# Two layer norms behind an output projection: where their sums, squared deviations and low parts are computed

## The chip, the cores and the metric

One core of a Trainium2 chip runs the whole program. The metric is the device time of one execution in microseconds; the median of three executions is shown. A core has TensorE (matrix products into the PSUM banks), VectorE, ScalarE, GpSimd (called Pool) and SyncE, which only issues transfers. The engines run side by side and wait for one another by semaphores.

## The reference

One layer of a hybrid backbone over 128 context tokens and 512 latent tokens with 1024 channels. What matters here is what follows the token mixers:

```
mix = concat([att, rg, hyo]) @ w_out
x   = layer_norm(ALPHA * x + g1 * mix, ln1_g, ln1_b)
u   = layer_norm(x) * (1 + sc2) + sh2
x   = layer_norm(ALPHA * x + g2 * hier_moe(u), ln2_g, ln2_b)

layer_norm(x): mu = mean(x); var = mean((x - mu)^2); (x - mu) * rsqrt(var + 1e-5) [* g + b]
```

hier_moe picks two of 16 experts for each token from logits of u, so every row of u is needed before the experts start. All of it is float32.

## The kernel before

The 640 tokens are five row tiles of 128 (TT = 5, tile 0 is the context). A row tile has 1024 channels in the free dimension. Weights and activations of a large product are split in a high part (a copy in a shorter float type, made by ScalarE) and a low part (the rest, made by a subtraction on VectorE or Pool), and each product is three products of parts.

In the stage around the change TensorE's order is written out by hand (L1602 to L1612): for tile i it runs mix(i), the output projection of the tile, 48 products of 512 columns into two banks; then u2trans(i - 1), eight transposes of the finished rows U2 of the tile before; then logits(i - 2), 16 small products with the router's weights. Behind tile 4 there are seven filler products (dense(7), L1620), then u2trans(4) and logits(4), on which the routing depends.

VectorE's loop over the tiles (L2127 to L2154) takes each bank of mix(i) times the gate g1 (L2136), adds ALPHA times the old rows (L2138), collects statistics of each half row (L2139, L2140), waits for the square root from ScalarE (l1_std), scales the row in two passes (normalise: L1771 to L1773), collects statistics again (L2145, L2146), makes the low part of the row tile i + 2 for a later mix (rows_mixed_low, L2086), waits for the second square root and scales again into U2, counted in u2_rdy.

ScalarE's loop (L1065 to L1075) copies the transposes of tile i - 1 to SBUF (u2t_copy), takes the square root for the first norm, makes the high part of row tile i + 2 when that is tile 3 or 4 (rows_mixed_high; it also counts uth_rdy), and takes the square root for the second norm. The high and low parts of tile i lie in two buffers in turn (MTH, MTL); mix(i) waits for both (uth_rdy and utl_rdy, L1538, L1539).

Pool has one thing to do here: when U2 of a tile is ready it writes the tile to u_scr in DRAM (L724 to L726); after all five, and after the routing, it gathers token rows from there for the experts. SyncE waits for all ten banks of the mixes (L610) and then loads the first experts' weights. The first MoE work of ScalarE and VectorE (gate_up_high, gate_up_low of expert 0) follows the loops above.

The last norm of the kernel, behind the experts (L2309 to L2326 on VectorE, L1174 to L1180 on ScalarE), works in another way: the sum comes from the accumulator of the add (L2317), a small multiply makes the negative mean (L2318), ScalarE takes Square of the deviation with an accumulator (L1177) and then the square root of the mean (L1180).

Of the kernel before, what the change touches and what calls it, by code (L numbers as in the profile page):

```python
# [9 lines left out]
P = 128  # L10
D = 1024
KT = D // P
NCTX, NLAT = 128, 512
NTOK = NCTX + NLAT
TT = NTOK // P
# [8 lines left out]
ALPHA = 2.0 ** 0.25  # L24
# [37 lines left out]
def build(nc, t):  # L62
    F = mybir.dt.float32
    I32 = mybir.dt.int32
    ALU = mybir.AluOpType
    ACT = mybir.ActivationFunctionType
    AX = mybir.AxisListType
    V, S, G, T = nc.vector, nc.scalar, nc.gpsimd, nc.tensor

    ctx = ExitStack()  # L70
    with ctx:
        def sem(name):
            return ctx.enter_context(nc.semaphore(name))
# [3 lines left out]
        def split_view(name, at, *dims):  # L77

            with nc.sbuf_tensor(name + "_before", [P, at], F), \
                    nc.sbuf_tensor(name, [P, math.prod(dims)], mybir.dt.float32r) as a:  # L80
                if len(dims) == 3:
                    return a[:, :].rearrange("p (a b c) -> p a b c", a=dims[0], b=dims[1])
                return a[:, :].rearrange("p (a b) -> p a b", a=dims[0])
# [23 lines left out]
        MTH = [split_view(f"mix_high{j}", MTH_AT[j], KT, P) for j in range(3)]  # L107
        MTL = [split_view(f"mix_low{j}", MTL_AT[j], KT, P) for j in range(3)]
# [41 lines left out]
        stats = base.take(TT, 12)  # L150
        mv = base.take(TT, 2)
        rstd = base.take(TT)
        nmr = base.take(TT)
# [14 lines left out]
        MT = Region(MTAT, KT * NTOK).take(KT, NTOK)  # L168
# [87 lines left out]
        X1 = late.take(TT, D)  # L256
# [16 lines left out]
        sh2b = late.take(2, D)  # L273
        sc2b = late.take(2, D)
        l1g = late.take(D)
        l1b = late.take(D)
        g1b = late.take(2, D)
        U2 = late.take(TT, D)
# [18 lines left out]
        def col(name, i=0, rows=P):  # L297
            a = _COLS[name][0] + i
            return params[0:rows, a:a + 1]
# [31 lines left out]
        uth_rdy = sem("uth_rdy")  # L331
        utl_rdy = sem("utl_rdy")
# [51 lines left out]
        l1_var = sem("l1_var")  # L384
        l1_std = sem("l1_std")
        l1b_var = sem("l1b_var")
        half_ev = sem("half_ev")
        u2_rdy = sem("u2_rdy")
# [82 lines left out]
        def since(eng, s, v):  # L471

            if isinstance(v, int):
                if v > 0:
                    eng.wait_ge(s, v)
            else:
                eng.wait_ge(s, eng.snap(v))
# [164 lines left out]
        def _(eng):  # L642
# [78 lines left out]
                bias(g)  # L721


            for i in range(TT):  # L724
                eng.wait_ge(u2_rdy, i + 1)
                eng.dma_start(u_scr[i * P:(i + 1) * P, :], U2[:, i, :]).then_inc(scat, 16)  # L726
            eng.wait_ge(scat, 16 * TT)
            eng.wait_ge(slots_rdy, 2)
# [12 lines left out]
            with eng.Fori(0, eng.snap(np_ - 1)) as i:  # L741
                for q in range(2):
                    j = 1 - q
# [17 lines left out]
        def _(eng):  # L761
            count = {}

            def after(s, v=1):

                count[s] = count.get(s, 0) + v
                eng.wait_ge(s, count[s])
# [70 lines left out]
            for k in range(KT):  # L838
                eng.wait_ge(ut_mm, k + 1)
                S.activation(UTF[:, k, NCTX:NTOK], ut_lat_bank[k][:, :], ACT.Identity,  # L840
                             scale=modc[:, 2 * (8 + k) + 1:2 * (8 + k) + 2], bias=modc[:, 2 * k + 1:2 * k + 2]
# [47 lines left out]
            for m in range(22):  # L889
# [26 lines left out]
                else:  # L916
                    dst, c, sc = (QT, m - 10, 0.125) if m < 14 else (KTt, m - 14, 1.0)
# [48 lines left out]
            for j in range(2):  # L966
                eng.wait_ge(s_read, 4 * (j + 1))
                eng.wait_ge(rg_fin, 1)
                for hp in range(4):
                    u = 4 * j + hp  # L970
                    S.activation(PRc[:, u, :], B[2 - j][:, hp * P:(hp + 1) * P], ACT.Exp, bias=soft[:, 0, u:u + 1],
                                 accum_out=soft[:, 1, u:u + 1]).then_inc(p_rdy, 1)
# [37 lines left out]
            def rows_mixed_high(i):  # L1010

                if i >= 3:
                    eng.wait_ge(mix_mm, 2 * (i - 1))
                S.activation(MTH[1 + (i - 1) % 2 if i else 0], MT[:, :, i * P:(i + 1) * P], ACT.Copy).then_inc(uth_rdy, 1)

            for p in range(4, 20 + 1):
                for j in range(2 if p < 20 else 0):
                    u = 2 * p + j
                    eng.wait_ge(s_read, u + 1)
                    if p >= 6:  # L1020
                        eng.wait_ge(pt_mm, 2 * (p - 2) + j + 1)
                    S.activation(PR[p % 2][:, j, :], TS[p % 2][:, j, :], ACT.Exp, scale=-1.0, bias=soft[:, 0, u:u + 1],
                                 accum_out=soft[:, 1, u:u + 1]).then_inc(p_rdy, 1)
# [27 lines left out]
            def u2t_copy(i):  # L1051
                for b in range(2):
                    eng.wait_ge(u2t_mm, 2 * i + b + 1)
                    S.activation(U2T[:, 4 * b:4 * b + 4, i * P:(i + 1) * P],
                                 B[4 + b][:, :].rearrange("p (a b) -> p a b", a=4), ACT.Copy).then_inc(u2t_ev, 1)
                    after(u2t_ev)

            def gate_up_high(n, j, s, c):

                since(eng, gu_mm, n - 1)  # L1060
                if c % 2 == 0:
                    since(eng, wgu_in[c // 2][s], 16 * (n // 3 + 1) if isinstance(n, int) else (n - NE - j) * 8 + 16 * 6)
                S.activation(WGH[j][c], raw_gu[s][:, c, :, :], ACT.Copy).then_inc(wgh_rdy, 1)  # L1063

            for i in range(TT):  # L1065
                if i:
                    u2t_copy(i - 1)
                eng.wait_ge(l1_var, i + 1)
                S.activation(rstd[:, i:i + 1], mv[:, i, 1:2], ACT.Sqrt, bias=col("eps")).then_inc(l1_std, 1)
                after(l1_std)  # L1070
                if i + 2 in (3, 4):
                    rows_mixed_high(i + 2)
                eng.wait_ge(l1b_var, i + 1)
                S.activation(rstd[:, i:i + 1], mv[:, i, 1:2], ACT.Sqrt, bias=col("eps")).then_inc(l1_std, 1)
                after(l1_std)  # L1075
            for c in range(2):
                gate_up_high(0, 0, 0, c)
            u2t_copy(4)
            for c in range(2, 4):
                gate_up_high(0, 0, 0, c)  # L1080
# [54 lines left out]
            for c in range(4):  # L1135
                gate_up_high(1, 1, 1, c)
# [591 lines left out]
        def _(eng):  # L1728
            count = {}

            def after(s, v=1):

                count[s] = count.get(s, 0) + v
                eng.wait_ge(s, count[s])

            def step(ins):
                ins.then_inc(dv, 1)
                after(dv)

            tt_, ts_, stt = V.tensor_tensor, V.tensor_scalar, V.scalar_tensor_tensor  # L1740
# [28 lines left out]
            def normalise(dst, x, i, gain, bias):  # L1769

                step(V.reciprocal(rstd[:, i:i + 1], rstd[:, i:i + 1]))  # L1771
                step(stt(dst, x, mv[:, i, 0:1], gain, ALU.subtract, ALU.mult))
                return stt(dst, dst, rstd[:, i:i + 1], bias, ALU.mult, ALU.add)  # L1773
# [156 lines left out]
            for m in range(18):  # L1930
# [34 lines left out]
                if m < 6:  # L1965
# [5 lines left out]
                    half = 2 + NCTX + 256  # L1971
# [56 lines left out]
            for o in range(2):  # L2028
# [3 lines left out]
                for ft in range(5):  # L2032
                    eng.wait_ge(z_mm, 5 * o + ft + 1)
                    ya, yb, za, zb = ycols(ft)
                    a, b = B[3 + ft][:, 0:NHY], B[3 + ft][:, NHY:2 * NHY]
# [50 lines left out]
            def rows_mixed_low(i):  # L2086

                eng.wait_ge(uth_rdy, KT + i + 1)
                j = 1 + (i - 1) % 2 if i else 0
                tt_(MTL[j], MT[:, :, i * P:(i + 1) * P], MTH[j].bitcast(F), ALU.subtract).then_inc(utl_rdy, 1)  # L2090
# [33 lines left out]
                out_low(3, c)  # L2124
            rows_mixed_low(1)

            for i in range(TT):  # L2127
                c = 0 if i == 0 else 1
                eng.wait_ge(ld_x[i], 32)
                if i == 0:  # L2130
                    eng.wait_ge(ld_g1, 64)
                for b in range(2):
                    eng.wait_ge(mix_mm, 2 * i + b + 1)
                    half = slice(512 * b, 512 * (b + 1))

                    tt_(U2[:, i, half], B[2 * (i % 2) + b][:, :], g1b[:, c, half], ALU.mult).then_inc(mix_ev, 1)  # L2136
                    after(mix_ev)
                    step(stt(X1[:, i, half], X1[:, i, half], ALPHA, U2[:, i, half], ALU.mult, ALU.add))  # L2138
                    step(V.bn_stats(stats[:, i, 6 * b:6 * b + 6], X1[:, i, half]))  # L2139
                V.bn_aggr(mv[:, i, :], stats[:, i, :]).then_inc(l1_var, 1)  # L2140
                after(l1_var)
                eng.wait_ge(l1_std, 2 * i + 1)
                step(normalise(X1[:, i, :], X1[:, i, :], i, l1g, l1b))
                for b in range(2):
                    step(V.bn_stats(stats[:, i, 6 * b:6 * b + 6], X1[:, i, 512 * b:512 * (b + 1)]))  # L2145
                V.bn_aggr(mv[:, i, :], stats[:, i, :]).then_inc(l1b_var, 1)  # L2146
                after(l1b_var)
                if i + 2 < TT:
                    rows_mixed_low(i + 2)
                eng.wait_ge(l1_std, 2 * i + 2)  # L2150
                if i == 0:
                    eng.wait_ge(ld_late, 16 * 4)
                normalise(U2[:, i, :], X1[:, i, :], i, sc2b[:, c, :], sh2b[:, c, :]).then_inc(u2_rdy, 1)
                after(u2_rdy)  # L2154


# [314 lines left out]
```

## Time and profile before

| | us |
|---|---|
| three runs | 713.08, 706.84, 709.79 |
| median | 709.79 |
| span of the profiled execution | 706.5 |
| own time of the profiled execution | not listed; the lowest of the runs is 706.84 |
| TensorE busy | 658.6 |
| VectorE busy | 480.9 |
| ScalarE busy | 309.0 |
| Pool busy | 134.9 |

The span runs from the first to the last instruction of one profiled execution. Busy times are sums over the whole span. Times of rows below are microseconds from the start of the span. PE is TensorE, PEld its weight loads, DVE VectorE, ACT ScalarE, POOL GpSimd. In a row of the order of time the columns are start, duration, engine, line, operation, output and inputs, shape and count, and in brackets the idle time before it with what ended it.

### The profile page before, as it was taken

How to read it: one execution, taken by the hardware profiler on the slowest of the kernel's cores; microseconds unless marked ns; L12 is line 12 of the kernel's file. 1: busy time of each engine (PE TensorE's matmuls, PEld its weight loads, DVE VectorE, ACT ScalarE, POOL GpSimd, SP SyncE). 2: the span in 40 equal slices, each digit the busy share in tenths (PEclk: the TensorE clock that was granted, in tenths of full speed). 3: DMA queues.
4: the chain of work that ended last, by engine and by line, in shares of the span. 5: the costliest groups of instructions: out<-in, count | busy, mean ns of one | idle time of the engine just before them, and what ended most of it. 6: DMA issues, size and time to landing. Idle time of an engine off the chain costs nothing.

```text
span 706.5 us, 9443 instructions
## 1 busy us (share of the span) xinstructions
PE 658.6 (93%) x3416; PEld 492.3 (70%) x3416; DVE 480.9 (68%) x765; ACT 309.0 (44%) x505; POOL 134.9 (19%) x112
## 2 busy tenths in 40 slices
PE   7898999999999898998999999889999999999990
PEld 2236999999999555587887784466776677766440
DVE  5937687619936636568759987757676777756177
ACT  2836222334455420277731114135656565645231
POOL 0002332446522152314100000111101110000220
PEclk9999999999999999998999999899999999999995
DMA  9880732424312987289142029658999999988462
GB/s 307 347 296 9 281 90 90 128 73 155 93 59 83 308 320 298 90 251 309 56 150 89 31 99 417 261 181 324 420 423 424 420 417 425 352 319 307 141 244 119
DMA packets 38448, 162.63 MB, mean 230 GB/s; under 512 B 4225, under 2 KB 13825, under 8 KB 25603
## 3 DMA queue, kind: packets, MB, share of 16 engines
q1 hardware_dynamic: 26088, 111.72, 43.5%
q10 hardware_dynamic: 7338, 32.09, 11.5%
q0 software_dynamic: 4976, 18.22, 6.8%
q8 instruction: 27, 0.44, 0.2%
q14 instruction: 19, 0.15, 0.1%
HBM read 140.23 MB, written 21.01 MB: 228 GB/s over the span
## 4 chain that ended last, share of the span: by engine, by line
PE 70%; DVE 16%; DMA 5%; ACT 4%; issue 3%; ACTq 0%; POOL 0%; DVEq 0%; SPq 0%; POOLq 0%
PE bank L1656 13%; PE bank L1352 11%; PE bank L1353 11%; PE bank L1677 7%; PE bank L1547 4%; DMA arena<-in_w_mod 3%; PE bank L1190 2%; PE bank L1449 2%; DMA arena<-in_moe_w_gu 2%; PE bank L1617 2%; PE bank L1645 2%; PE bank L1519 2%; PE bank L1403 2%; PE bank L1721 2%; PE bank L1257 2%
## 5 line engine op out<-in xcount | busy, mean ns | idle before, releaser
L2175 DVE TENSOR_TENSOR gate_up_low<-arena,gate_up_high 128x1024 fp32r<-128x1024 f32 x80 | 94.3, 1221 | 49.6 <-ACT gate_up_high L1063 46.6
L1063 ACT ACTIVATE gate_up_high<-arena 128x1024 fp32r<-128x1024 f32 x80 | 80.0, 1054 | 8.5 <-DMA arena<-in_moe_w_gu 8.4
L669 POOL TENSOR_TENSOR w_low<-arena,w_high 128x1024 fp32r<-128x1024 f32 x22 | 53.6, 2438 | 151.0 <-ACT w_high L791 151.0
L1677 PE MATMUL bank<-arena 128*128 128x512 f32 x152 | 68.5, 593 | 0.8 <-ACT arena L1107 0.7
L1656 PE MATMUL bank<-gate_up_high,xt_high 128*128 128x512 f32 x152 | 61.0, 401 | 2.3 <-DVE xt_low L2261 2.3
L791 ACT ACTIVATE w_high<-arena 128x1024 fp32r<-128x1024 f32 x22 | 23.2, 1058 | 85.3 <-PE bank L1353 74.9
L1656 PE MATMUL bank<-gate_up_high,xt_low 128*128 128x512 f32 x152 | 59.4, 390 | 0.0
L1656 PE MATMUL bank<-gate_up_low,xt_high 128*128 128x512 f32 x152 | 59.3, 390 | 0.0
L1352 PE MATMUL bank<-u_high,w_high 128*128 128x320 f32 x176 | 56.0, 318 | 0.6 <-DVE u_low L1853 0.5
L1353 PE MATMUL bank<-u_high,w_low 128*128 128x320 f32 x176 | 54.4, 309 | 0.0
L1352 PE MATMUL bank<-u_low,w_high 128*128 128x320 f32 x176 | 54.4, 309 | 0.0
L1352 PE MATMUL bank<-u_high,w_low 128*128 128x320 f32 x176 | 54.4, 309 | 0.0
L1353 PE MATMUL bank<-u_low,w_high 128*128 128x320 f32 x176 | 54.4, 309 | 0.0
L1353 PE MATMUL bank<-u_high,w_high 128*128 128x320 f32 x176 | 54.4, 309 | 0.0
L1677 PEld LDWEIGHTS bank<-arena 128*128 128x128 f32 x152 | 27.4, 190 | 28.6 <-issue 28.6
L732 POOL DMA_INDIRECT arena<-u_scr,tokens x17 | 16.6, 979 | 152.2 <-PE bank L1645 128.9
L1656 PEld LDWEIGHTS bank<-gate_up_high,xt_high 128*128 128x128 f32 x152 | 28.7, 189 | 9.2 <-DVE xt_low L2261 2.3
L1352 PEld LDWEIGHTS bank<-u_high,w_high 128*128 128x128 f32 x176 | 33.1, 188 | 2.3 <-DVE u_low L1853 1.6
L1353 PEld LDWEIGHTS bank<-u_high,w_high 128*128 128x128 f32 x176 | 33.1, 188 | 0.0
L1352 PEld LDWEIGHTS bank<-u_high,w_low 128*128 128x128 f32 x176 | 33.0, 188 | 0.0
L1352 PEld LDWEIGHTS bank<-u_low,w_high 128*128 128x128 f32 x176 | 33.0, 188 | 0.0
L1353 PEld LDWEIGHTS bank<-u_low,w_high 128*128 128x128 f32 x176 | 33.0, 188 | 0.0
(339 smaller groups left out, 1399.5 us busy)
## 6 DMA issues: line engine op xcount, KB each, us to landing
arena<-in_moe_w_gu SPq DMA_DIRECT2D x40, 1024.0 KB, 8.3
arena<-in_w_mod SPq DMA_DIRECT2D x24, 1024.0 KB, 7.1
arena<-in_moe_w_down ACTq DMA_DIRECT2D x13, 1024.0 KB, 9.1
arena<-in_w_in SPq DMA_DIRECT2D x11, 1024.0 KB, 5.8
y_scr<-arena ACTq DMA_DIRECT2D x19, 512.0 KB, 6.1
arena<-in_moe_w_down SPq DMA_DIRECT2D x6, 1024.0 KB, 8.5
arena<-in_x SPq DMA_DIRECT2D x10, 512.0 KB, 8.2
y_scr<-arena SPq DMA_DIRECT2D x10, 512.0 KB, 6.9
```

What stands on the lines that cost most here:

```text
L669: G.tensor_tensor(WL[s_][:, :, w], ring[s_][:, :, w], WH[m % 2].bitcast(F), ALU.subtract).then_inc(wl_rdy, 1)
L732: eng.indirect_dma_start(xg[j], None, u_scr, bass.IndirectOffsetOnAxis(ap=which, axis=0)).then_inc(xg_in[j], 16)
L791: S.activation(WH[m % 2], ring[(m // 2) % 2][:, :, (m % 2) * P:(m % 2 + 1) * P], ACT.Copy).then_inc(wh_rdy, 1)
L1063: S.activation(WGH[j][c], raw_gu[s][:, c, :, :], ACT.Copy).then_inc(wgh_rdy, 1)
L1190: last = mm(bank[32 * g:32 * g + 32, :], cond32[k], w[:, 512 * g:512 * (g + 1)], start=(k == 0), stop=(k == KT - 1))
L1257: last = mm(bank[:, :], TAPS[q][:, 2 * odd + a, ft * P:(ft + 1) * P], src[:, 1 + 2 * odd + a, :], start=(a == 0), stop=(a == 1))
L1352: mm(B[1 + m % 2][:, 0:HALF], w, u[k][:, HALF:NTOK], start=first, stop=end)
L1353: last = mm(B[3 + m % 2][:, 0:HALF], w, u[k][:, 0:HALF], start=first, stop=end)
L1547: last = mm(B[2 * (i % 2) + b][:, :], x[j][:, k, :], w[p][c][:, k % 2, :], start=(k == 0 and q == 0), stop=(k == KT - 1 and q == 2))
L1656: last = mm(B[j][:, :], x[j][:, k, :], w[k // 2][:, k % 2, :], start=(k == 0 and q == 0), stop=(k == KT - 1 and q == 2))
L1677: last = mm(B[4 + b][:, :], hT[j][:, k, :], raw_dn[s][:, k, b * 512:(b + 1) * 512], start=(k == 0), stop=(k == 1))
L2175: tt_(WGL[s][c], raw_gu[s][:, c, :, :], WGH[j][c].bitcast(F), ALU.subtract).then_inc(wgl_rdy, 1)
```

## The change

Both norms of the loop take their sum from the accumulator of a pass that VectorE makes anyway. The add now covers the whole row in one instruction behind both evacuations; the second pass of the first scaling accumulates too. VectorE then computes the negative mean (centre) and signals ScalarE, which takes Square of the row with the negative mean as bias and an accumulated output, and then the square root of the mean (deviation). Square writes its elements to U2, whose content is no longer needed or not yet made at that time. The low parts of row tiles 2, 3 and 4 move from VectorE to Pool: tile 2 ahead of the loop over u_scr, tiles 3 and 4 in that loop between the wait for U2 of tile 0 or 1 and its write. Buffers and TensorE's order stay as they are.

```diff
@@ gpsimd
+            def rows_mixed_low(i):
+
+                eng.wait_ge(uth_rdy, KT + i + 1)
+                eng.wait_ge(utl_rdy, KT + i)
+                j = 1 + (i - 1) % 2
+                G.tensor_tensor(MTL[j], MT[:, :, i * P:(i + 1) * P], MTH[j].bitcast(F), ALU.subtract).then_inc(utl_rdy, 1)
+
+            rows_mixed_low(2)
             for i in range(TT):
                 eng.wait_ge(u2_rdy, i + 1)
+                if i < 2:
+                    rows_mixed_low(i + 3)
                 eng.dma_start(u_scr[i * P:(i + 1) * P, :], U2[:, i, :]).then_inc(scat, 16)
@@ scalar
+            def deviation(i):
+
+                step(S.activation(U2[:, i, :], X1[:, i, :], ACT.Square, bias=nmr[:, i:i + 1], accum_out=mv[:, i, 1:2]))
+                S.activation(rstd[:, i:i + 1], mv[:, i, 1:2], ACT.Sqrt, scale=1.0 / D, bias=col("eps")).then_inc(l1_std, 1)
+                after(l1_std)
+
                 eng.wait_ge(l1_var, i + 1)
-                S.activation(rstd[:, i:i + 1], mv[:, i, 1:2], ACT.Sqrt, bias=col("eps")).then_inc(l1_std, 1)
-                after(l1_std)
+                deviation(i)
                 if i + 2 in (3, 4):
                     rows_mixed_high(i + 2)
                 eng.wait_ge(l1b_var, i + 1)
-                S.activation(rstd[:, i:i + 1], mv[:, i, 1:2], ACT.Sqrt, bias=col("eps")).then_inc(l1_std, 1)
-                after(l1_std)
+                deviation(i)
@@ vector
+            def centre(i):
+
+                return ts_(nmr[:, i:i + 1], mv[:, i, 0:1], -1.0 / D, None, ALU.mult)
+
+            def scaled_rows(dst, i, gain, bias, total=None):
+
+                step(V.reciprocal(rstd[:, i:i + 1], rstd[:, i:i + 1]))
+                step(stt(dst, X1[:, i, :], nmr[:, i:i + 1], gain, ALU.add, ALU.mult))
+                return stt(dst, dst, rstd[:, i:i + 1], bias, ALU.mult, ALU.add, accum_out=total)
+
             for i in range(TT):
...
                     tt_(U2[:, i, half], B[2 * (i % 2) + b][:, :], g1b[:, c, half], ALU.mult).then_inc(mix_ev, 1)
                     after(mix_ev)
-                    step(stt(X1[:, i, half], X1[:, i, half], ALPHA, U2[:, i, half], ALU.mult, ALU.add))
-                    step(V.bn_stats(stats[:, i, 6 * b:6 * b + 6], X1[:, i, half]))
-                V.bn_aggr(mv[:, i, :], stats[:, i, :]).then_inc(l1_var, 1)
+                step(stt(X1[:, i, :], X1[:, i, :], ALPHA, U2[:, i, :], ALU.mult, ALU.add, accum_out=mv[:, i, 0:1]))
+                centre(i).then_inc(l1_var, 1)
                 after(l1_var)
                 eng.wait_ge(l1_std, 2 * i + 1)
-                step(normalise(X1[:, i, :], X1[:, i, :], i, l1g, l1b))
-                for b in range(2):
-                    step(V.bn_stats(stats[:, i, 6 * b:6 * b + 6], X1[:, i, 512 * b:512 * (b + 1)]))
-                V.bn_aggr(mv[:, i, :], stats[:, i, :]).then_inc(l1b_var, 1)
+                step(scaled_rows(X1[:, i, :], i, l1g, l1b, mv[:, i, 0:1]))
+                centre(i).then_inc(l1b_var, 1)
                 after(l1b_var)
-                if i + 2 < TT:
-                    rows_mixed_low(i + 2)
                 eng.wait_ge(l1_std, 2 * i + 2)
                 if i == 0:
                     eng.wait_ge(ld_late, 16 * 4)
-                normalise(U2[:, i, :], X1[:, i, :], i, sc2b[:, c, :], sh2b[:, c, :]).then_inc(u2_rdy, 1)
+                scaled_rows(U2[:, i, :], i, sc2b[:, c, :], sh2b[:, c, :]).then_inc(u2_rdy, 1)
                 after(u2_rdy)
```

## Rows read from the trace of the kernel before

**Rows 1.** The page: its first line and the busy time of TensorE and VectorE.

```profile
span 706.5 us, 9443 instructions
...
PE 658.6 (93%) x3416; PEld 492.3 (70%) x3416; DVE 480.9 (68%) x765; ACT 309.0 (44%) x505; POOL 134.9 (19%) x112
```

**Rows 2.** Busy time in two stretches: PE, PEld, DVE, ACT, POOL, granted clock, DMA.

```profile
391.55:405.10 13.55, 13.52 (x65) 11.53 (x66) 12.56 (x17) 2.84 (x5) 0.54 (x1) 0.87 0.10 40
405.10:418.00 12.90, 12.90 (x71) 11.03 (x70) 11.43 (x16) 1.78 (x4) 0.53 (x1) 1.00 0.10 41
```

**Rows 3.** Groups by line, 364 to 432 us: busy, mean ns; idle before.

```profile
L1547 PE MATMUL bank<-out_high,mix_low 128*128 128x512 f32 x68 | 27.1, 399 | 0.0
...
L2145 DVE BATCH_NORM_STATS2 arena<-arena 128x6 f32<-128x512 f32 x10 | 6.9, 695 | 0.3
...
L2090 DVE TENSOR_TENSOR mix_low<-arena,mix_high 128x1024 fp32r<-128x1024 f32 x4 | 4.9, 1225 | 2.2 <-ACT mix_high L1014 2.1
```

**Rows 4.** Order of time on VectorE, 364 to 432 us.

```profile
366.65 0.69 DVE L2136 TENSOR_TENSOR arena<-bank,arena 128x512 f32<-128x512 f32 x1
...
383.04 0.16 DVE L1771 RECIPROCAL arena<-arena 128x1 f32<-128x1 f32 x1 [0.49 <-ACT arena L1069]
...
391.56 0.69 DVE L2136 TENSOR_TENSOR arena<-bank,arena 128x512 f32<-128x512 f32 x1
...
405.13 0.69 DVE L2136 TENSOR_TENSOR arena<-bank,arena 128x512 f32<-128x512 f32 x1
...
420.66 0.69 DVE L2136 TENSOR_TENSOR arena<-bank,arena 128x512 f32<-128x512 f32 x1 [0.49 <-PE bank L1547]
...
431.42 0.07 DVE L2177 MEMSET arena<- 128x16 f32 x1
```

**Rows 5.** Order of time on TensorE, 350 to 480 us.

```profile
378.01 1.09 PE L1586 MATMUL bank<-arena 128*128 128x128 f32 x8 [0.58 <-DVE arena L1773]
...
391.58 1.09 PE L1586 MATMUL bank<-arena 128*128 128x128 f32 x8 [1.56 <-DVE arena L1773]
...
394.21 0.74 PE L1547 MATMUL bank<-out_high,mix_high 128*128 128x512 f32 x1
...
398.17 0.39 PE L1547 MATMUL bank<-out_high,mix_low 128*128 128x512 f32 x1
398.40 0.39 PE L1547 MATMUL bank<-out_low,mix_high 128*128 128x512 f32 x1
```

**Rows 6.** The chain that ended last, 418 to 440 us: start, length, piece.

```profile
424.91 7.80 PE bank L1617 x14
432.71 0.45 PE bank L1586 x4
```

**Rows 7.** Order of time on VectorE in the last norm.

```profile
679.53 1.23 DVE L2317 SCALAR_TENSOR_TENSOR arena<-arena 128x1024 f32<-128x1024 f32 x1
...
680.80 0.15 DVE L2318 TENSOR_SCALAR arena<-arena 128x1 f32<-128x1 f32 x1
```

**Rows 8.** Order of time on ScalarE in the last norm.

```profile
678.81 1.28 ACT L1180 ACT_TABLE_LOAD   x1
680.11 0.29 ACT L1180 ACTIVATE arena<-arena 128x1 f32<-128x1 f32 x1
680.99 1.15 ACT L1177 ACTIVATE arena<-arena 128x1024 f32<-128x1024 f32 x1 [0.59 <-DVE arena L2318]
...
682.26 0.29 ACT L1180 ACTIVATE arena<-arena 128x1 f32<-128x1 f32 x1
```

**Rows 9.** Order of time on VectorE, 123 to 137 us.

```profile
127.17 2.74 DVE L1875 SCALAR_TENSOR_TENSOR arena<-arena 128x643 f32<-128x643 f32 x3
...
130.59 4.77 DVE L1875 SCALAR_TENSOR_TENSOR arena<-arena 128x643 f32<-128x643 f32 x3
```

**Rows 10.** Order of time on Pool, 123 to 137 us.

```profile
131.95 2.73 POOL L669 TENSOR_TENSOR w_low<-arena,w_high 128x1024 fp32r<-128x1024 f32 x1 [5.17 <-ACT w_high L791]
```

**Rows 11.** Two lines of VectorE: shortest, median, longest ns.

```profile
L1885 DVE SCALAR_TENSOR_TENSOR arena<-arena x4: 293/294/2686, 160.3 to 207.0; 128x128 f32<-128x128 f32 x4
L1962 DVE COPY arena<-bank x4: 509/526/541, 178.6 to 200.6; 128x192 f32<-128x192 f32 x4
```

## The prediction

> **What bounds the kernel now.** The page comes first: TensorE is busy 658.6 of 706.5 us and VectorE 480.9 [rows 1]. That is an average over stages and doesn't say who waits in the stage that changes. The table of stretches shows both engines full there: from 391.55 to 405.10 TensorE is busy 13.52 and VectorE 12.56 of 13.55 us, in the next tile 12.90 and 11.43 of 12.90 [rows 2]. So either may set the pace, and the order of time has to tell. On VectorE a tile that also makes a low part takes 13.57 us (391.56 to 405.13 [rows 4]), one that makes none takes the 12.90 of its stretch [rows 2]. TensorE's own load is much the same: transposes of tile 1 at 391.58, mix(3) at 394.21 [rows 5], so transposes and logits take 2.6, and the 48 products of a mix, one each 0.228 us (398.17 to 398.40), take 10.9: 13.5 us.
> Who waits for whom changes along the way. At tiles 0 and 1 TensorE is through with its mix and waits for U2: 0.58 us before 378.01 and 1.56 before 391.58 [rows 5]. From tile 2 on U2 comes first (VectorE leaves tile 2 at 405.13 [rows 4]; TensorE ends mix(3) at 394.21 + 10.9 + 1.6 of slow clock, below, or 406.9) and TensorE sets the pace. Behind tile 4, seven filler products take 7.80 us to 432.71 [rows 6], while U2 of tile 4 is ready just before 431.42 [rows 4]: 1.3 us of VectorE's time are covered there. Routing hangs on those transposes, and all that follows moves with them.
>
> **Statistics.** VectorE loses twenty half-row BN_STATS (0.695 each [rows 3]) and ten aggregations. The last norm of the kernel already works the new way, so its rows give the prices. A wide add with an accumulator takes 1.27 to the next start (679.53 to 680.80 [rows 7]). Behind the small multiply that starts there, ScalarE starts Square 0.19 later (680.99) and Sqrt 1.27 after that (682.26 [rows 8]). In the stage that changes, the reciprocal comes 0.49 behind VectorE's last instruction [rows 4]; the Sqrt's 0.29 and the way back take 0.39 of it. So from the small multiply to the reciprocal it is 0.19 + 1.27 + 0.39 = 1.85. First norm, from the first evacuation to the reciprocal: today six half-row passes at 0.73 (0.69 and the gap), 0.21 for the aggregation, 0.46: 5.05. New: 0.73 x 2 + 1.27 + 1.85 = 4.58, a gain of 0.47. Second norm: today 1.46 + 0.21 + 0.49 = 2.16 without a low part and 2.85 with one; new 1.85 + 0.05 for the accumulator = 1.90, a gain of 0.26 or 0.95. With nothing else a tile would fall from 13.57 or 12.90 to 12.1. What else stands in ScalarE's queue doesn't delay this: the copies of the previous tile's transposes end 1.75 behind a mix, and the first Square is due 2.2 behind it; the high part (1.06) follows a first Sqrt, and the second Square is due 3 us behind that.
>
> **Table load.** Today ScalarE loads Sqrt's table while it waits for the first sums. Now Square comes first. In the last norm it ran without a load of its own, and the load stood between Square and Sqrt (678.81, Sqrt at 680.11 [rows 8]). Once, in tile 0, this puts 1.30 us on VectorE's chain.
> The Trainium skill (ScalarE: Activation LUTs, What ACT_TABLE_LOAD costs) adds a drain of about 1.38 us to the load's 1.28. By that page tile 0 would be 2.7 later, by the row 1.3; the trace disagrees with the page here.
>
> **Low parts on Pool.** Each takes 1.14 us of VectorE's issue today (1.225 busy [rows 3], overlapping the next), of which 0.46 hides a wait. On Pool the same form takes about 2.4, and an earlier stage shows what it does to VectorE. Three chained multiply-adds of 643 elements, inputs in SBUF, took 2.74 us alone and 4.77 [rows 9] when Pool's subtraction ran from 131.95 to 134.68. Pool's one took 2.73 [rows 10]: it first waited for the second of the three, and then the third waited for all of Pool. A multiply-add of 128 elements took 2.686 for 0.294; copies from PSUM weren't held, 509 to 541 ns with Pool or without [rows 11].
> Pool starts 0.08 behind the high part that it needs. Low part 2: Pool runs from 365.5 to 367.95, the wide add of tile 0 is due at 367.4, 0.45 lost (evacuations read PSUM). Low parts 3 and 4: the high part starts at the end of the first Sqrt of tile 1 or 2 and takes 1.06. The first scaling pass starts 0.3 behind that Sqrt and takes 1.29. Pool, ready at 1.1, waits for its end and then takes 2.4; the second scaling pass is held and ends 1.15 behind Pool: 2.25 lost in each of the two tiles. Bounds of this cost: zero if VectorE keeps its turn and Pool runs while VectorE waits for the second Square; 2.4 if all of it is in the way. I take 2.25, for the row at 131.95 is the same situation.
> The Trainium skill (SBUF — State Buffer, Who interferes with whom) says that a VectorE instruction with two SBUF inputs contends with a GpSimd instruction that reads SBUF, and that the loser waits it out. By that rule the tiles lose the 2.25 and the change comes out slower, without it faster; the rows agree with it.
> Pool's queue: the writes of U2 rows 0 and 1 to u_scr now stand behind low parts 3 and 4, about 10 us later. Their reader is the gather behind routing, which is later than all five writes, so this costs nothing. mix(3) and mix(4) need their low parts from 396 and 411; they are there at 388.3 and 402.7.
>
> **The sum.** Tile 0, from the second half's evacuation at 366.65 [rows 4]: 0.73 + 1.27 + 1.85 = 3.85 to the reciprocal, 0.45 held, 1.30 table, then 0.20 + 1.32 + 1.33 to the second small multiply, 1.85, and 0.20 + 1.32 + 1.29: U2 at 379.75 where today it is just before 378.0: +1.8. Tile 1: 12.1 + 2.25 = 14.35 against 13.57, +0.8, so 394.05. Tile 2 the same: 408.5, +3.4 in all. TensorE: transposes of tile 1 at 394.1 for 391.58, +2.5. mix(3) began at half clock (0.74 us a product for 0.39 [rows 5, 3], granted clock 0.87 over the stretch [rows 2]); the stretch lacks 0.13 x 13.55 = 1.7 us of clock, and the mix lost 1.6. Ahead of it were 4.3 us of idle time and small products. If it does so again, the transposes of tile 2 come +2.5; if not, they wait for U2 until 408.55, +1.6. Should mix(2) start slow behind its longer gap, it ends at 393.2, still ahead of U2 of tile 1, and costs nothing. From there TensorE's chain is fixed. VectorE's tile 4, from its second evacuation, is 11.4 for 10.7 (420.66 to 431.4 [rows 4]), since a half-row pass no longer overlaps the mix; of the 1.3 under the filler 0.6 is left. So the transposes of tile 4, and the rest, come +1.6 to +2.5; I take +2.0, between them. Expert weights are asked for at the end of mix(4) and needed behind tile 4, both 2 us later: no new wait.
> The profiled execution's own time isn't listed; its span of 706.5 is 3.3 below the median of 709.79, to which I add: 711.8 us.
>
> **Rivals.** (a) *Pool is no obstacle*, or slips into VectorE's wait for Square. For: that wait is 1.7 us. Against: the row at 131.95. Then tile 0 is 1.35 late, tile 1 at 391.5, tile 2 at 403.6; the gap ahead of mix(3) shrinks from 1.56 to 0.3 and its slow start may go: -2.1, 707.7, and with a part of the hold left about 709.3. (b) *A table load at every change between Square and Sqrt*, slower. Place: VectorE's wait in each norm. It decides as soon as two loads stand in one tile, for TensorE then waits in all of them. Ten pairs with two loads of 1.28 are 25.7, about +24: 734 us. Against: five pairs in the last norm had one load [rows 8]. (c) *More half-clock starts*: the gaps before the transposes of tiles 0 and 1 grow to 2.5 us each, and clock may also fall elsewhere. Each costs about 1.6; two more where nothing covers them give 715 us. (d) *Nothing that counts changes*, because TensorE alone paces the stage: 709.8; against it are the two gaps in which it waits.
>
> **The numbers.** My case 0.57, (a) 0.22, (b) 0.02, (c) 0.12, (d) 0.07. Three runs of before spread from 706.84 to 713.08, so a median is itself uncertain by some 2 us. The range takes in -2.1 to +3 of the cases and that uncertainty: 706.5 to 716.0. A measurement of this kernel tells a change from none at about 1% (7 us). Faster by more has no mechanism here: 0.02; slower by more is (b) and the tail of (c): 0.05; within 1%: 0.93.
>
> **What would show it.** One table load between the first Square and the first Sqrt. The second scaling pass of the first norm at about 3.5 us in tiles 1 and 2, at 1.28 in tiles 3 and 4. U2 ready at about 379.8, 394, 408.5; transposes of tile 4 near 434.7. Passes of 1.3 there and transposes near 430.6 would be (a); a load per pair is (b). I am wrong if tiles 1 and 2 don't stretch, or if the shift at tile 4 isn't carried to the end.

## The result and the profile after

The changed kernel takes 712.51 us (median of 20 runs, 706.27 to 719.24) against 708.46 for the kernel before (20 runs beside it, 702.20 to 718.84). The ratio is 1.0055 with a 95% interval of 1.0031 to 1.0079: about 3.9 us slower, by less than the 1% that I had set as the bound of no change. The forecast was 711.8 us.

Every ratio leaves out the executions more than 1.5% above the fastest of the same kernel, so one very fast execution can put a ratio and the medians at odds (before has one of 700.57 beside the first measurements of experiments 1 to 4), and the profiled executions of the changed kernel, of experiment 3 and of experiment 6 are among those left out.

The profiled execution of after has a span of 717.4 us, 10.9 more than before, and most of that isn't the change: the second evacuation of tile 0 stands at 372.78 where it stood at 366.65 [rows 4], and nothing that TensorE does ahead of it was altered. (Between the two evacuations of tile 0 there are 2.2 us in both kernels.) So the profiles below are measured from that evacuation up to the first transposes of tile 4, on which routing hangs; I call this the stage. First the kernel before, cut at the transposes of each tile (columns as in [rows 2], the last line the sum over the five stretches):

```profile
366.65:378.01 11.36, 10.78 (x48) 8.60 (x47) 10.51 (x15) 0.68 (x3) 0.00 (x0) 1.00 0.61 229
378.01:391.58 13.57, 12.02 (x56) 9.76 (x57) 12.56 (x18) 2.85 (x5) 0.61 (x1) 1.00 0.09 39
391.58:406.80 15.22, 15.22 (x73) 12.86 (x74) 14.14 (x20) 2.84 (x5) 1.07 (x2) 0.89 0.11 44
406.80:420.40 13.60, 13.60 (x74) 11.62 (x73) 11.91 (x17) 1.78 (x4) 0.53 (x1) 1.00 0.15 61
420.40:432.55 12.15, 12.15 (x56) 7.63 (x55) 10.45 (x15) 3.79 (x6) 0.53 (x1) 0.86 0.94 367
sum 65.90, PE 63.76 PEld 50.46 DVE 59.57 ACT 11.95 POOL 2.74; mean PE 12.75 PEld 10.09 DVE 11.91 ACT 2.39 POOL 0.55
```

The same cut of the changed kernel:

```profile
372.78:385.94 13.16, 10.77 (x49) 8.60 (x47) 8.14 (x13) 4.36 (x7) 1.28 (x1) 1.00 0.52 196
385.94:400.13 14.19, 13.62 (x56) 11.02 (x56) 10.41 (x14) 5.33 (x9) 3.17 (x2) 0.88 0.09 37
400.13:414.34 14.21, 13.81 (x73) 11.55 (x73) 10.43 (x14) 5.33 (x9) 3.11 (x2) 1.00 0.09 38
414.34:429.57 15.23, 15.23 (x72) 12.85 (x73) 9.07 (x14) 4.27 (x8) 1.07 (x2) 0.89 0.17 69
429.57:441.73 12.16, 12.16 (x56) 7.65 (x55) 8.01 (x14) 6.27 (x10) 0.11 (x1) 0.86 0.90 354
sum 68.95, PE 65.59 PEld 51.67 DVE 46.06 ACT 25.55 POOL 8.73; mean PE 13.12 PEld 10.33 DVE 9.21 ACT 5.11 POOL 1.75
```

VectorE's busy time fell by 13.5 us (59.57 to 46.06), and the stage became 3.05 us longer. (The time in which a pass is held counts as busy.) Its work went down; its chain didn't, for it waits for Square on ScalarE and for Pool. Here is VectorE in the order of time, tile 0 and then the second scaling pass of tiles 1, 2 and 3:

```profile
373.50 1.64 DVE L2161 SCALAR_TENSOR_TENSOR arena<-arena 128x1024 f32<-128x1024 f32 x1
...
378.32 0.17 DVE L2147 RECIPROCAL arena<-arena 128x1 f32<-128x1 f32 x1 [2.98 <-ACT arena L1071]
...
392.07 3.30 DVE L2149 SCALAR_TENSOR_TENSOR arena<-arena 128x1024 f32<-128x1024 f32 x1
...
397.28 0.16 DVE L2147 RECIPROCAL arena<-arena 128x1 f32<-128x1 f32 x1 [1.71 <-ACT arena L1071]
...
406.27 3.30 DVE L2149 SCALAR_TENSOR_TENSOR arena<-arena 128x1024 f32<-128x1024 f32 x1
...
420.47 1.28 DVE L2149 SCALAR_TENSOR_TENSOR arena<-arena 128x1024 f32<-128x1024 f32 x1
```

And Pool and ScalarE beside them:

```profile
371.65 2.41 POOL L729 TENSOR_TENSOR mix_low<-arena,mix_high 128x1024 fp32r<-128x1024 f32 x1 [29.65 <-ACT mix_high L1024]
391.68 2.61 POOL L729 TENSOR_TENSOR mix_low<-arena,mix_high 128x1024 fp32r<-128x1024 f32 x1 [17.62 <-ACT mix_high L1024]
...
405.89 2.60 POOL L729 TENSOR_TENSOR mix_low<-arena,mix_high 128x1024 fp32r<-128x1024 f32 x1 [11.05 <-ACT mix_high L1024]
```

```profile
376.63 1.28 ACT L1071 ACT_TABLE_LOAD   x1
377.92 0.29 ACT L1071 ACTIVATE arena<-arena 128x1 f32<-128x1 f32 x1
```

Pool's low part 3 begins at 391.68, first waits for the pass that VectorE is in (2.61 rather than 2.4), and the next pass, which starts at 392.07, ends 1.08 us behind Pool: 3.30 us where the same line takes 1.28 when Pool is idle. Low part 2 does the same to the wide add of tile 0, 1.64 for 1.23. The table load stands between the first Square and the first Sqrt, and the wait ahead of the first reciprocal is 2.98 where the others are 1.7. TensorE pays as follows: it waits 2.39 us ahead of the transposes of tile 0 (0.58 before [rows 5]), and mix(4) starts at half clock, where before it was mix(3). Mix(2) starts at half clock too (granted clock 0.88 in its stretch), which costs nothing, since TensorE still waits 0.58 us behind it:

```profile
385.94 1.46 PE L1600 MATMUL bank<-arena 128*128 128x128 f32 x8 [2.39 <-DVE arena L2149]
...
400.13 1.10 PE L1600 MATMUL bank<-arena 128*128 128x128 f32 x8 [0.58 <-DVE arena L2149]
...
414.34 1.09 PE L1600 MATMUL bank<-arena 128*128 128x128 f32 x8 [0.40 <-DVE arena L2149]
...
417.31 0.63 PE L1561 MATMUL bank<-out_high,mix_low 128*128 128x512 f32 x1
```

### The profile page after: what moved, and what is told of

Read it like the earlier page. It is cut to its first block, busy times and chain, and to the rows that moved or that the text cites. A ratio compares the mean times of both kernels' runs of the same rounds, so it can differ in the third digit from the quotient of the medians.

```text
span 717.4 us, 9449 instructions
## 1 busy us (share of the span) xinstructions
PE 664.7 (93%) x3416; PEld 497.2 (69%) x3416; DVE 467.4 (65%) x747; ACT 321.4 (45%) x525; POOL 144.5 (20%) x115
## 4 chain that ended last, share of the span: by engine, by line
PE 68%; DVE 15%; DMA 7%; ACT 5%; issue 3%; SPq 1%; ACTq 0%; POOL 0%; DVEq 0%; POOLq 0%
PE bank L1670 12%; PE bank L1366 10%; PE bank L1367 10%; PE bank L1691 7%; PE bank L1561 3%; DMA arena<-in_w_mod 3%; DMA arena<-in_moe_w_gu 2%; PE bank L1204 2%; PE bank L1631 2%; PE bank L1463 2%; PE bank L1659 2%; PE bank L1533 2%; PE bank L1417 2%; PE bank L1735 2%; DVE arena L2149 2%
```

## The experiments

H is the theory of the prediction: two things on VectorE's chain, Pool's reads and the table load, cost more than the cheaper statistics give. Rival S: the chain through Square is itself the loss. Each edit is against the changed kernel unless it says otherwise. The stage is read from the one profiled execution of each kernel, and so is the stage before, 65.90. Code between the lines shown is left out.

**1. Low parts back on VectorE.**

```diff
-            rows_mixed_low(2)                       # gpsimd, with its definition, and rows_mixed_low(i + 3) in its loop
...
                 centre(i).then_inc(l1b_var, 1)      # vector
                 after(l1b_var)
+                if i + 2 < TT:
+                    rows_mixed_low(i + 2)
```

> The changed kernel with its three low parts back on VectorE, behind the second small multiply, where VectorE waits for Square anyway. Theory H (Pool's reads hold VectorE's wide passes): the wide passes stay at 1.28, the low parts (1.14) vanish in the wait of 1.75, tiles 1 and 2 take 12.2 us; only the table load (+1.3) is left in tile 0. Transposes of tile 4 come 63.7 to 65.7 us behind the second evacuation of tile 0 (before 66.06, changed kernel 69.11); ratio to before 0.996 to 1.000. Rival S (the chain through Square costs more than the statistics it replaces): no better than the changed kernel, 68 to 69 us and ratio 1.004 or more.

Measured: stage 64.19 us. 707.80 against 708.49 in the medians, yet a ratio of 1.004 (1.0007 to 1.0072), which is above the 0.996 to 1.000 that H expected. The two are at odds, so it was measured again:

> The kernel with new statistics and all low parts on VectorE once more, since its ratio (1.004) and its look (transposes of tile 4 at 64.19 for 65.9) point to different sides. Theory H: transposes of tile 4 63.7 to 65.7 us, ratio 0.996 to 1.000. If the ratio of 1.004 was no accident: above 1.001 again, and something behind the stage is longer.

Stage 65.50, ratio 0.9988 (0.9945 to 1.0030), medians 707.72 and 709.82. H holds in its place and, by the stage (64.19 and 65.50 for 68.95), in its size; S, which expected 68 to 69, falls. The two ratios, 1.004 and 0.9988, bear the size out only loosely. The low part now lies inside the wait for Square, of which 0.4 us is left (VectorE, tile 1):

```profile
386.51 0.15 DVE L2133 TENSOR_SCALAR arena<-arena 128x1 f32<-128x1 f32 x1
386.70 1.23 DVE L2094 TENSOR_TENSOR mix_low<-arena,mix_high 128x1024 fp32r<-128x1024 f32 x1
388.31 0.16 DVE L2137 RECIPROCAL arena<-arena 128x1 f32<-128x1 f32 x1 [0.38 <-ACT arena L1061]
```

**2. Only the low parts moved** (edit against the kernel before: statistics as they were, low parts 2 to 4 on Pool).

> The kernel before with nothing changed but the place of the low parts: statistics as before, low parts 2, 3 and 4 on Pool. Theory H: second scaling pass of the first norm 3.3 us in tiles 1 and 2, these tiles 14.9 us rather than 13.57, U2 of tile 2 2.5 us later, transposes of tile 4 66.8 to 68.4 us behind the second evacuation of tile 0; ratio 1.001 to 1.004. Rival S: taking 1.14 us of work from VectorE in three tiles helps or does nothing, 64.5 to 66.1 us, ratio 0.998 to 1.000.

Measured: stage 68.76, 711.27 us, ratio 1.0063 (1.0032 to 1.0093). The move alone makes the kernel slower, by more than the 1.004 expected, and at the place that was expected, the second pass of a scaling (L1783): first norm of tile 1, second norm of tile 1, first norm of tile 2:

```profile
382.14 3.30 DVE L1783 SCALAR_TENSOR_TENSOR arena<-arena 128x1024 f32<-128x1024 f32 x1
389.09 1.28 DVE L1783 SCALAR_TENSOR_TENSOR arena<-arena 128x1024 f32<-128x1024 f32 x1
396.99 3.29 DVE L1783 SCALAR_TENSOR_TENSOR arena<-arena 128x1024 f32<-128x1024 f32 x1
```

The stage is 0.4 above the expectation's end, for mix(3) had some 6.8 us at half clock (16.87 us at a granted clock of 0.80); the stretch of transposes 2 to 3 was

```profile
390.44:407.31 16.87, 16.87 (x72) 14.51 (x73) 15.40 (x19) 2.84 (x5) 3.64 (x3) 0.80 0.12 50
```

**3. Table load ahead of the loop.**

```diff
             rows_mixed_high(2)
+            step(S.activation(rstd[:, 0:1], col("eps"), ACT.Sqrt))
```

> The changed kernel with one Sqrt of a constant column ahead of ScalarE's loop, so that the table load falls into its wait for the first sums. Theory H: first reciprocal 1.7 behind the small multiply in tile 0 rather than 2.98, U2 of each of tiles 0 to 2 1.3 earlier, transposes of tile 4 66.1 to 67.8 us behind the second evacuation of tile 0; ratio 1.000 to 1.003. If the load is covered elsewhere anyway, 69.1 and 1.0055 as in the changed kernel.

Measured: the first reciprocal waits 1.77 rather than 2.98, and the transposes of tile 0 come at 11.93 us rather than 13.16: the load was on the chain.

```profile
381.48 0.17 DVE L2148 RECIPROCAL arena<-arena 128x1 f32<-128x1 f32 x1 [1.77 <-ACT arena L1072]
```

But the stage is 68.76, 1 us above what was expected, and the ratio is 1.0048 (1.0013 to 1.0082) where at most 1.003 was expected. The 1.2 us was given back in mix(3), again some 6.8 us at half clock (stretch of 16.88 us at 0.80). This profile is of the slowest execution of all twelve (723.52, median 711.34).

**4. Both edits.** Low parts on VectorE and the table load ahead of the loop.

> Both edits: low parts on VectorE in its wait, table load ahead of the loop. Theory H: U2 of tile 0 11.4 us behind the second evacuation (before 11.3), tiles 1 and 2 12.2 us, TensorE waits at most 0.5 us at tiles 0 and 1, transposes of tile 4 63.0 to 64.8 us behind the second evacuation of tile 0, TensorE the bound from tile 1 on; ratio 0.995 to 0.998. Rival S: ratio above 1. A third view (VectorE's time in this stage is covered whatever it does): all four kernels at 1.000.

Measured: stage 62.65, 0.35 below what was expected; 705.01 us for 708.49 before, ratio 0.9984 (0.9950 to 1.0018), whose interval takes in no change. All four mixes ran at full clock.

**5. Low parts on Pool in two halves.** The same work on Pool, in other places.

```diff
             for i in range(TT):
+                if i in (1, 2):
+                    eng.wait_ge(l1b_var, i + 1)
+                    rows_mixed_low(i + 2, slice(0, 4), False)
                 eng.wait_ge(u2_rdy, i + 1)
-                if i < 2:
-                    rows_mixed_low(i + 3)
+                if i in (1, 2):
+                    rows_mixed_low(i + 2, slice(4, 8))
```

(The function takes the part of the tile as an argument, and only the last half counts utl_rdy.)

> The changed kernel, low parts 3 and 4 still on Pool, but each in two halves put where VectorE does nothing that reads two inputs from SBUF: the first half behind VectorE's second small multiply of tile 1 or 2 (it waits 1.75 for Square there), the second half behind U2 of the tile (evacuations from PSUM). Theory H: same work on the same engines, no hold: second scaling pass 1.28 rather than 3.30 in tiles 1 and 2, these tiles 12.2 us, transposes of tile 4 64.3 to 66.2 us behind the second evacuation of tile 0 (changed kernel 68.95), ratio 0.997 to 1.001. Rival P (Pool's work slows VectorE wherever it lies, or its place in the queue does): 68 to 69 us, ratio 1.004 or more.

Measured: scaling passes 1.28 or 1.29 throughout, stage 64.27 (0.03 below the expected range). In the stage Pool's work isn't the cost; its place is. The time doesn't settle it: the ratio is 1.000 (0.996 to 1.004), but the medians are 710.95 for 708.47, and the changed kernel measured beside it had 710.86. In tile 1 the pass of VectorE and Pool's two halves are now

```profile
387.40 1.29 DVE L2156 SCALAR_TENSOR_TENSOR arena<-arena 128x1024 f32<-128x1024 f32 x1
```

```profile
388.98 1.28 POOL L729 TENSOR_TENSOR mix_low<-arena,mix_high 128x512 fp32r<-128x512 f32 x1 [6.86 <-DVE arena L2150]
393.53 1.28 POOL L729 TENSOR_TENSOR mix_low<-arena,mix_high 128x512 fp32r<-128x512 f32 x1 [3.27 <-DVE arena L2156]
```

and the two stretches that were 14.2

```profile
381.27:393.45 12.18, 12.00 (x56) 9.76 (x57) 8.40 (x14) 5.34 (x9) 1.88 (x2) 1.00 0.10 43
393.45:407.08 13.63, 13.63 (x72) 11.69 (x73) 9.07 (x14) 5.33 (x9) 4.44 (x5) 1.00 0.10 40
```

**6. Pool writes and doesn't read.** Low parts 3 and 4 replaced by two memsets each.

> The changed kernel, but low parts 3 and 4 are not computed: in their place Pool writes zeros to the same buffers twice (two memsets, 2.1 us in all), so it reads nothing from SBUF. The rest is as in the changed kernel. Theory H (it is Pool's reading that holds an instruction with two SBUF inputs): second scaling pass 1.28 us in tiles 1 and 2, tiles of 12.2 us, transposes of tile 4 64.3 to 66.2 us behind the second evacuation of tile 0. If any Pool instruction beside it holds VectorE: 2.9 to 3.3 us and tiles of 13.8 to 14.2.

Measured (order of time, VectorE and Pool of tile 1): the scaling pass runs beside both memsets and takes 1.29.

```profile
392.53 1.29 DVE L2153 SCALAR_TENSOR_TENSOR arena<-arena 128x1024 f32<-128x1024 f32 x1
```

```profile
392.11 0.95 POOL L732 MEMSET mix_low<- 128x1024 f32 x1 [17.59 <-ACT mix_high L1028]
393.12 0.96 POOL L733 MEMSET mix_low<- 128x1024 f32 x1
```

Stage 65.99, as expected. It was run twice, too few for a ratio. So neither a busy Pool nor its writes hold VectorE here, which leaves what the subtraction does and the memset doesn't: it reads. The Trainium skill (SBUF — State Buffer, Who interferes with whom) states just this limit: contention with a GpSimd instruction that reads SBUF, none with one that only writes it.

**7. The changed kernel again.**

> The changed kernel itself on the same chip as the others. Theory H with the clock (VectorE's lateness makes TensorE wait, and the mixes behind the waits start at half clock): 1.003 to 1.008 again; second scaling passes 3.3 in tiles 1 and 2, at least one stretch at half clock among the mixes 1 to 4, transposes of tile 4 67.4 to 70.5 us behind the second evacuation of tile 0. If 1.0055 was drift of the chip: 0.998 to 1.002.

Measured: ratio 1.0054 (1.0021 to 1.0086), stage 68.26, wide passes 3.3 again, TensorE waiting 2.29 and 2.19 us ahead of the transposes of tiles 0 and 1, and a half-clock start in mix(3):

```profile
390.12:405.37 15.25, 15.25 (x72) 12.88 (x73) 11.10 (x14) 5.33 (x9) 3.66 (x3) 0.89 0.09 35
```

**8. Filler in TensorE's waits.** Why do mixes start at half clock?

```diff
+                if i in (1, 3):
+                    for b in range(2 if i == 1 else 1):
+                        mm(B[7][:, :], ident, consts[:, 2 * KT:], start=True, stop=True)
                 if i >= 1:
                     u2trans(i - 1)
```

> The changed kernel with filler products on TensorE where it waits: two (1.7 us) ahead of the transposes of tile 0 (wait 2.4) and one (0.85) ahead of those of tile 2 (wait 0.4). If the half-clock starts come from the waits: no half-clock start in mix(2), fewer in mix(3) and mix(4), transposes of tile 4 67.2 to 68.0 us behind the second evacuation, ratio 1.002 to 1.004. If the clock falls wherever the small products stand: 69.4 us or more, ratio 1.006.

Measured: stage 70.76, ratio 1.0125 (1.0085 to 1.0166; six executions). No gain, so the first expectation missed and the second (69.4 us or more) holds, but the filler was badly placed: this time the second long wait was ahead of the transposes of tile 1 (2.19 us, unfilled), mix(3) had some 6.7 us at half clock, and the filler ahead of tile 2's transposes stood in front of a late TensorE. So once more with the condition `i in (1, 2)` and two products at both:

> The changed kernel with two filler products (1.7 us) on TensorE ahead of the transposes of tile 0 and of tile 1, the two places where it waits 2.2 to 2.4 us. If the half-clock starts among the mixes come from these two waits: none there, mixes of 10.9 to 11.0 us, transposes of tile 4 67.0 to 68.0 us behind the second evacuation of tile 0, ratio 1.002 to 1.005. If not: one or two half-clock stretches in mixes 2 to 4 as before, 68.3 to 70.8 us, ratio 1.005 or more.

Measured: stage 69.00, ratio 1.0028 (0.9993 to 1.0064). The stage is 1 us above the first expectation and inside the second. Mix(2) and mix(3) ran at full clock, but mix(4) again began at half clock (stretch of 15.25 at 0.89). Filling the two long waits didn't do away with these starts.

**9. The add in halves, then the router products apart** (both on top of experiment 4).

```diff
-                step(stt(X1[:, i, :], ..., accum_out=mv[:, i, 0:1]))
-                centre(i).then_inc(l1_var, 1)
+                    step(stt(X1[:, i, half], ..., accum_out=stats[:, i, b:b + 1]))   # for each half, behind its evacuation
+                ts_(nmr[:, i:i + 1], stats[:, i, 0:1], stats[:, i, 1:2], -1.0 / D, ALU.add, ALU.mult).then_inc(l1_var, 1)
```

> The best so far (low parts on VectorE, table load ahead of the loop) with the add of each tile in two half rows again, each behind its evacuation and with its own accumulator; the small multiply adds both sums. The first half's add then runs beside the mix again. U2 of tile 0 10.9 us behind the second evacuation rather than 11.46, TensorE bound from tile 0 on, U2 of tile 4 0.4 to 0.5 earlier behind its second evacuation; transposes of tile 4 61.5 to 62.3 us behind the second evacuation of tile 0 (62.65 without the split), ratio 0.993 to 0.998. Rival: VectorE's half is covered, 62.6 and the same ratio as without the split.

Measured: transposes of tile 0 at 11.00 us rather than 11.49 as expected, but the stage is 64.44, a miss of 2 us: the last stretch was 13.82 us long at 0.75 of the clock, since the filler behind the router products ran at half clock. Ratio 0.9962 (0.9934 to 0.9989). Then, on TensorE:

```diff
-            logits(3)
             eng.wait_ge(mix_ev, 8)
-            dense(7)
+            dense(3)
+            logits(3)
+            dense(4)
```

> The kernel with low parts on VectorE, table load ahead of the loop and the add in halves; on TensorE the router products of tile 3 now stand behind the third of the seven filler products instead of directly behind those of tile 2. If the filler's half-clock start comes from the 4.4 us of transposes and router products ahead of it: filler at full clock, VectorE the bound at tile 4, transposes of tile 4 61.6 to 62.4 us behind the second evacuation of tile 0 (64.44 in the look without this edit), ratio 0.992 to 0.996. If not: 62.5 to 64.5 and 0.995 to 0.997.

Measured: stage 61.95, 704.57 us, ratio 0.9938 (0.9904 to 0.9973); medians 704.57 and 709.82. This is 0.6% below before, and below the changed kernel too. That the place of the router products did it isn't shown by the times, since the interval overlaps that of 0.9962; the stage shows it, in one profile of each. All five stretches are at full clock, and at the end TensorE waits 0.71 us for VectorE:

```profile
414.76:426.09 11.33, 10.62 (x56) 6.92 (x54) 7.23 (x12) 6.28 (x10) 0.00 (x0) 1.00 0.93 368
sum 61.95, PE 60.63 PEld 48.59 DVE 45.41 ACT 24.46 POOL 2.21; mean PE 12.13 PEld 9.72 DVE 9.08 ACT 4.89 POOL 0.44
```

| kernel | U2 of tile 2 | stage | ratio (95%) |
|---|---|---|---|
| before | 38.5 | 65.90 | 1 |
| changed | 41.5 | 68.95 | 1.0055 (1.0031 to 1.0079) |
| changed again | 41.5 | 68.26 | 1.0054 (1.0021 to 1.0086) |
| only the move to Pool | 41.0 | 68.76 | 1.0063 (1.0032 to 1.0093) |
| low parts on VectorE | 36.9 | 64.19 | 1.004 (1.0007 to 1.0072) |
| the same again | 37.8 | 65.50 | 0.9988 (0.9945 to 1.0030) |
| Pool in halves | 37.4 | 64.27 | 1.000 (0.996 to 1.004) |
| Pool writes, two executions | 38.4 | 65.99 | |
| table early | 40.3 | 68.76 | 1.0048 (1.0013 to 1.0082) |
| waits of tiles 0 and 2 filled | 41.4 | 70.76 | 1.0125 (1.0085 to 1.0166) |
| waits of tiles 0 and 1 filled | 41.6 | 69.00 | 1.0028 (0.9993 to 1.0064) |
| low parts on VectorE, table early | 35.7 | 62.65 | 0.9984 (0.9950 to 1.0018) |
| and add in halves | 35.7 | 64.44 | 0.9962 (0.9934 to 0.9989) |
| and router products apart | 35.7 | 61.95 | 0.9938 (0.9904 to 0.9973) |

U2 of tile 2 is where VectorE goes on to tile 3, both in us behind the second evacuation of tile 0. In "the same again" mix(2) began at half clock, which made tile 2 later by 0.9.

## Why the prediction came out as it did

**The forecast**, 711.8 us and slower within 1%, held: 712.51, +3.9 us by the ratio for +2.0 forecast. The direction and the mechanism were right; one term was too small. That 711.8 lies within 0.7 of 712.51 is partly luck: it was added to 709.79, the median of three, where 20 executions have 708.46, and this made up for 1.3 of the 1.9 us by which the added term was too small.

**Statistics.** Right. The waits for Square are 1.71 to 1.77 us, so 1.9 from small multiply to reciprocal for 1.85 forecast, and a tile without Pool takes 12.1 to 12.2 (forecast 12.1).

**Table load.** Right: 1.28 at the place named, 1.2 us off the chain when it was moved. The wait is 2.98, so 1.2 to 1.3 more than the others. The drain of 1.38 us that the Trainium skill (ScalarE: Activation LUTs, What ACT_TABLE_LOAD costs) adds doesn't show here: 1.29 from the load's start to Sqrt's, and 1.23 gained by moving the load.

**Low parts on Pool.** Right in kind, somewhat too large: 2.02 each (3.30 less 1.28) for 2.25, and 0.41 for 0.45 in tile 0. The pass goes on 1.08 behind Pool, and it began while Pool was already at work. U2 of tile 0 came at 13.14 where 13.1 was forecast, tile 1 took 14.2 for 14.35, U2 of tile 2 stood at 41.5 for 41.85.

**Rivals (a), (b), (d).** Fell: the passes are 3.3 and not 1.3; one load, not ten; moving VectorE's chain by 3 us moved the stage. Experiment 5 comes near to what (a) would have been (stage -1.6 for -2.1).

**Where it missed: TensorE's chain behind tile 2.** The step said "from there TensorE's chain is fixed" and gave +1.6 to +2.5. (The lower end is a small slip: 394.21 + 10.9 + 1.6 is 406.7 and not 406.9, the next transposes stand at 406.79, and U2 at 408.55 is then +1.8.) In the two profiles of the changed kernel the stage is +3.05, past that range, and +2.36, inside it. I had counted the half-clock start only where the kernel before had it, in mix(3). In the first profile it stood in mix(4) (15.23 us for 13.60), where it adds to VectorE's lateness rather than running beside it; in the second in mix(3). This is rival (c) in part. As far as the profiles show, the mis-sized term is the clock: in the three profiles with low parts 3 and 4 where the change puts them and no filler (changed, changed again, table early) one mix was longer by 1.6, 1.6 and 3.3 us, of which 1.6, 1.1 and 2.7 came on top of VectorE's lateness.

**What stays open.** In the four profiles in which VectorE left tile 2 after 40 us and nothing was filled, a mix that nothing covered started at half clock each time; in the eight at 38.5 or less it did in three (before, Pool writes, low parts on VectorE again). So lateness and slow starts go together, but filling the two waits didn't remove them (experiment 8), and one profile of each kernel is little: before has only one too, and its 65.90 holds a slow start of 1.6. The rest between the +2.4 to +3.05 of the stage and the +3.9 of the ratio is inside the interval (2.2 to 5.6 us); no place behind the stage is longer in a way that repeats: from the transposes of tile 4 to the end of the span it is 274.0 us before, 275.7 and 273.7 in the changed kernel.

## What to carry to other kernels

Before work is moved to Pool, look at what VectorE reads at that time: a pass with two SBUF inputs beside Pool's subtraction of 2.4 us cost VectorE 2.02 us, evacuations from PSUM and a wait cost nothing, and the same work in halves in such gaps held nothing. When statistics move to another engine, VectorE gets a wait, and that wait is the place for the work that one wanted to move away. And when the order of functions on ScalarE changes, ask where the table load now stands.

## What the runs showed of the hardware

A held VectorE instruction doesn't lose all of Pool's time: it ended 1.08 us behind Pool where alone it takes 1.28. Two Pool memsets of 0.95 us beside the same pass held nothing. Seven filler products behind two sets of router products in a row (4.4 us without wide products) ran partly at half clock in 11 of the 13 profiles with that order (at full clock in experiments 4 and 5); with three of them put between the two sets they ran at full clock in the one profile taken, and the stage was the shortest of all.
